# A ring of six value-page groups, partly requested by ScalarE, in the cached attention of a decoder step

### What is the reference?

```python
past = cache_kv[page_table, :, c].reshape(Bd, past_len, N_KV, HEAD_DIM)
...
p = masked_softmax(s.reshape(shp[0], shp[1], shp[2], shp[3], -1), mask).reshape(shp)
return jnp.einsum('bgzqkl,bgqkld->bgzqd', p.astype(q.dtype), vg)
```

### Which lines change?

The value groups of all sequences are numbered n = 4b + g, and group n lies in place n % 6 of a ring: the four old places and two new areas. A group from the sixth on waits until group n - 6 has been used, the fourth and fifth wait for the end of the prompt's attention. GpSimd requests the groups with n % 3 of 0 or 1, ScalarE those with n % 3 = 2, after its second copy of turned weights in each sequence (one group, in sequence 3 two). Each request of a group reads four page numbers into registers and issues four transfers.

```diff
+        VG = [vpg[:, 4 * r:4 * r + 4, :] for r in range(NGRP)] + [area(GF, 13696, 4, 256), area(SF, 6656, 4, 256)]
...
-        V_loaded = [sem(f"V_loaded{g}") for g in range(NGRP)]
+        V_loaded = [sem(f"V_loaded{r}") for r in range(6)]
...
+        def load_values(eng, n):
+            r = n % 6
+            if n < 6:
+                eng.wait_ge(m["p_out"], KT)
+            else:
+                eng.wait_ge(m["V_used"], n - 5)
+            _, ns = nc.values_load_multi_w_load_instructions(ptrow[0:1, 4 * n:4 * n + 4], engines=[eng.engine], min_val=0,
+                                                             max_val=NPOOL - 1)
+            for k, page in enumerate(ns):
+                src = cache[bass.ds(page, 1), :, 3, :, :].rearrange("a t g d -> t (a g d)")
+                eng.dma_start(VG[r][:, k, :], src).then_inc(V_loaded[r], 16)
...
-            for b in range(1, NB - 1):
-                for g in range(NGRP):
-                    pool.wait_ge(m["V_used"], NGRP * (b - 1) + g + 1)
-                    load_group(pool, b, g, 3, vpg, V_loaded[g])
+            for n in range(NGRP, NGRP * (NB - 1)):
+                if n % 3 != 2:
+                    load_values(pool, n)
...
-                    page = vpg if b < NB - 1 else kpg
+                    n = NGRP * b + g
+                    page = VG[n % 6] if b < NB - 1 else kpg[:, 4 * g:4 * g + 4, :]
...
-                        pe.wait_ge(V_loaded[g], 64 * b)
+                        pe.wait_ge(V_loaded[n % 6], 64 * (n // 6 + n % 6 // 4))
...
                 for i in range(6):
                     probs_out(b, i)
+                    if i == 1:
+                        for n in range(NGRP * b + 2, NGRP * b + 6):
+                            if n % 3 == 2 and NGRP <= n < NGRP * (NB - 1):
+                                load_values(act, n)
```

More of the change, by code:

```diff
@@ L971, in values @@
                     for k in range(4 * g, 4 * g + 4):
-                        mm = value(0, 7 + k, P, page[:, k, :], last=k == NPAGE - 1)
+                        mm = value(0, 7 + k, P, page[:, k - 4 * g, :], last=k == NPAGE - 1)
                     mm.then_inc(m["V_used"], 1)
```

### What does the profiler show before the change?

The page is one execution under the profiler, slowest core; times in us unless marked ns, Lnnn a source line. Parts: engine busy times, 40 slices in busy tenths (PEclk is TensorE's granted clock), DMA queues, the critical chain, the costliest instruction groups (busy, mean ns, idle before and its releaser), DMA issues.

```text
span 1706.4 us, 31569 instructions
## 1 busy us (share of the span) xinstructions
PE 1638.6 (96%) x11163; PEld 1515.7 (89%) x11163; DVE 1094.4 (64%) x2050; ACT 695.4 (41%) x1060; POOL 228.4 (13%) x339
## 2 busy tenths in 40 slices
PE   8999999899999969999999999999997988999997
PEld 7999999788788769999999999999765658999997
DVE  6666555688879777666555566655576565766644
ACT  5333343455555554333333333334464443433222
POOL 0000004054445300000000100000242540000000
PEclk9999999799999979999999999999798899999999
DMA  5445456143434543443458444345506983444342
GB/s 187 150 151 194 139 174 219 66 137 115 136 99 136 213 167 138 152 152 128 150 176 232 155 149 148 133 150 182 173 1 214 299 279 124 148 147 147 125 153 99
DMA packets 70999, 266.09 MB, mean 156 GB/s; under 512 B 11611, under 2 KB 32476, under 8 KB 55674
## 3 DMA queue, kind: packets, MB, share of 16 engines
q1 hardware_dynamic: 54378, 203.39, 34.7%
q0 software_dynamic: 16224, 57.48, 10.6%
q10 hardware_dynamic: 320, 4.19, 1.1%
HBM read 261.37 MB, written 12.64 MB: 161 GB/s over the span
## 4 chain that ended last, share of the span: by engine, by line
PE 90%; DVE 3%; issue 2%; ACT 2%; DMA 2%; POOLq 1%; POOL 0%; SPq 0%; DVEq 0%; ACTq 0%
PE PSA L564 25%; PE PSA L565 25%; PE PSA L566 25%; PE PSA L668 3%; PE PSA L948 2%; PE PSA L856 1%; PE PSA L896 1%; DMA G_f<-in_cache_kv 1%; PE PSA L916 1%; PE PSA L865 1%; PE PSA L883 1%; PE PSA L699 1%; PE PSA L698 1%; PE PSA L749 1%; POOLq L352 1%
## 5 line engine op out<-in xcount | busy, mean ns | idle before, releaser
L564 PE MATMUL PSA<-H_f32r,S_f32r 128*128 128x320 f32 (+1 forms) x2080 | 684.8, 329 | 18.5 <-DVE H_f32r L1583 9.6
L566 PE MATMUL PSA<-H_f32r,S_f32r 128*128 128x320 f32 (+1 forms) x2080 | 669.9, 322 | 0.0
L565 PE MATMUL PSA<-H_f32r,S_f32r 128*128 128x320 f32 x1824 | 566.6, 311 | 0.0
L1445 DVE TENSOR_TENSOR S_f32r<-W,S_f32r 128x2048 fp32r<-128x2048 f32 (+1 forms) x177 | 362.8, 2049 | 109.2 <-ACT S_f32r L1081 100.7
L564 PEld LDWEIGHTS PSA<-H_f32r,S_f32r 128*128 128x128 f32 x2080 | 395.2, 190 | 30.0 <-issue 17.5
L1081 ACT ACTIVATE S_f32r<-W 128x2048 fp32r<-128x2048 f32 (+1 forms) x177 | 303.3, 1714 | 254.7 <-PE PSA L566 254.2
L566 PEld LDWEIGHTS PSA<-H_f32r,S_f32r 128*128 128x128 f32 x2080 | 394.9, 190 | 12.0
L565 PEld LDWEIGHTS PSA<-H_f32r,S_f32r 128*128 128x128 f32 x1824 | 345.1, 189 | 0.5
L565 PE MATMUL PSA<-G_f32r,S_f32r 128*128 128x320 f32 (+1 forms) x960 | 321.2, 335 | 0.0
L1114 ACT ACTIVATE tmp<-tmp 128x320 f32<-128x320 f32 x96 | 45.3, 472 | 441.5 <-DVE tmp L1520 441.5
L564 PE MATMUL PSA<-G_f32r,S_f32r 128*128 128x320 f32 x704 | 218.1, 310 | 0.0
(11 more groups left out here) (249 smaller groups left out, 1411.0 us busy)
## 6 DMA issues: line engine op xcount, KB each, us to landing
W<-in_w_up SPq DMA_DIRECT2D x87, 1024.0 KB, 4.8
W<-in_w_down SPq DMA_DIRECT2D x64, 704.0 KB, 4.0
W<-in_w_pw SPq DMA_DIRECT2D x12, 1024.0 KB, 5.1
G_f<-in_cache_kv POOLq DMA_DIRECT2D x96, 128.0 KB, 4.6
G_f<-in_cache_keys SPq DMA_DIRECT2D x64, 128.0 KB, 3.3
W<-in_win_cache SPq DMA_DIRECT2D x16, 512.0 KB, 7.7
S_f<-in_cache_keys SPq DMA_DIRECT2D x64, 128.0 KB, 2.9
out_win_sample<-in_state_kv_win POOLq DMA_DIRECT2D x1, 8064.0 KB, 9.3
```

Of the source, the lines that this page charges most:

```text
L564: pe.matmul(out, w[0], x[0], start=start, stop=False)
L565: pe.matmul(out, w[0], x[1], start=False, stop=False)
L566: return pe.matmul(out, w[1], x[0], start=False, stop=stop)
L1445: dve.tensor_tensor(lo, raw, hi, ALU.subtract).then_inc(m["lo_ready"], 1)
```

### How fast was the old version?

| What | us |
|---|---|
| median of three runs | 1708.36 (1706.05 to 1710.19) |
| the profiled execution's own time | 1708.13 |
| its span in the profile | 1706.4 |
| TensorE busy | 1638.6 (96%) |
| ScalarE busy | 695.4 (41%) |
| GpSimd busy | 228.4 (13%) |
| start of the page scores of sequences 1 to 7 | 1293.87, 1309.05, 1329.97, 1345.15, 1366.18, 1381.37, 1401.95 |
| end of the last value products | 1422.3 |

### What happened to the run time?

New time over old: 1.0091, so slower.

The changed kernel took 1728.07 us (median of 8 runs, 1718.18 to 1733.94), the kernel before 1709.28 us (median of 8 runs, 1706.05 to 1719.85). The ratio is 1.0091, with a 95% interval of 1.0058 to 1.0124: slower by 0.9%. The profiled execution after has a span of 1726.2 us, 19.8 more than before.

A forecast was written before the change was run, and what follows sets the result against it. The prediction took TensorE to bound the kernel, in cached sequences only every other time. Minus 16.9 us of page waits and plus 20 us of idle time net plus 3, with about 4 us for the clock: 1715 us, range 1695 to 1730.

The forecast's parts named there:

- Waits for pages go, minus 16.9 us: Value products of the cached sequences: TensorE's waits for late value pages in three long sequences vanish, minus 16.9 us.
- ScalarE's asking becomes TensorE idle, plus 20 us: Between two evictions of turned probabilities: ScalarE's requests idle TensorE about 2.5 us a group, eight groups, plus 20 us.
- The clock, plus 4 us: Score products behind the seven new gaps: some gaps of about 2 us lower TensorE's clock, about 4 us added.
- the sum: Cached sequences: minus 16.9 us of waits, plus 20 us idle, net plus 3, then about 4 us for the clock.
- That the kernel would be slower: Whole kernel: slower by over 0.2%, chance 0.50; faster by over 0.2% had 0.36, within 0.2% had 0.14.
- The rival in which ScalarE's queue, the ring or its earlier transfers cost the time: Follow-up rivals, no chance given: ring or earlier transfers cost time, 1720 us or more; ScalarE's queue or transfers, 1715 to 1730.
- The forecast's strongest way to the other side: ScalarE's requests: about 1.3 us a group, no gap lowers the clock, gain 16.9 less 10, to 1701 us; no separate chance.

### Why was the prediction right, and which term was too small?

**The main cause.** ScalarE asks for a group of value pages between two copies that TensorE's turning waits for. That makes TensorE idle in seven places and lowers its clock through the scores behind each. With the same ring and GpSimd asking for everything, the cached sequences (from their first page scores to the projection behind them) took 134.1 us; with ScalarE's asking as in the change, 173.0 us: 38.9 us for eight groups. Against the 151.0 us of the kernel before, the ring itself gained 17.0, so 22.0 are left as loss in that stretch, and the timed medians differ by 18.8 us (1728.07 against 1709.28).

**Waits for pages go, minus 16.9 us: right.** In the kernel before every second stage (from one sequence's page scores to the next's) took 5.4 to 5.8 us longer than the 15.2 of the others, because GpSimd needs 3.7 us a group and could start only when the place was free. With the ring and GpSimd alone, all stages took 15.2 us and the whole kernel 1695.71 us, against 1714.78 for the kernel before in the same comparison, a ratio of 0.9876 (0.9831 to 0.9921). The forecast also counted on GpSimd being left with two thirds of the groups; with six places it was in time with all of them.

**ScalarE's asking becomes TensorE idle, plus 20 us: right in kind, a little low.** The forecast took 2.5 us a group from requests on SyncE (0.33 us) and the time GpSimd spends between groups (1.4 us). Measured: 2.51, 2.79, 3.20, 6.99, 2.67, 2.86 and 2.61 us of idle time, 23.6 in all, less six times 0.23 that is there anyway: 22.2 us. The reading of numbers added less than assumed (0.74 us behind the copy, in place of 1.4), the four requests more (1.9 to 2.9 us a group, in place of 1.3).

**The clock, plus 4 us: the term that failed.** The forecast let only some of the seven gaps lower the clock, from one row of the kernel before (slow products behind a wait of 1.90 us). All seven did. The scores behind them took 39.2 us where seven times 3.65 is 25.6, so 13.6 us, and six of the turnings 1.67 or 1.68 in place of 1.11, so 3.4 us: 17 us together. With 22.2 of idle time that makes 39.2, against the 38.9 measured between the two ways of asking. The forecast of 1715 us with 17 in place of 4 and 22 in place of 20 is 1730, where 1728.07 was measured; the range of 1695 to 1730 held it only at its end, by its width and not by the sum. That the kernel would be slower was given a chance of one half.

**That the asking fits elsewhere.** The rival in which ScalarE's queue, the ring or its earlier transfers cost the time is refuted by two runs, both to be compared with 1714.78 us for the kernel before. With the same requests spread one by one behind four copies, and the numbers read before the exponentials, the kernel took 1694.6 us and the clock stayed full. With a block put into the kernel before, as useless readings on ScalarE without a transfer and with the old ring of four, it took 1742.06 us. The forecast's strongest way to the other side, that ScalarE asks in about 1.3 us a group and the clock does not fall, did not come: the first copy behind a block started 2.7 to 3.3 us after the one before it had ended (7.1 in sequence 3), and the clock fell each time.

**What the sum overlooked.** The sum takes the waits off and then adds the gaps, and that comes out, since no wait was left in the changed kernel. But it credits the ring with what the gap does by itself: with a block of readings in the kernel before, which made stages of 20.6 to 26.1 us, no value product waited for a page although the ring had four places. GpSimd's 14.8 us for four groups fit into such a stage. The changed kernel's stages take 19.9 to 24.4 us, so its longer ring probably had nothing left to remove; the change with four places was not run.

### What carries over to other kernels?

Before a request for a transfer is put on a computing engine, look at who waits for that engine's next instruction: the same requests cost 39 us over eight groups in one block with the reading of their page numbers between two copies, and about 1 us one by one under the copies with the reading done earlier (135.2 against 134.1 us). A new gap on TensorE is to be priced twice, once as idle time and once as the slower clock behind it; here the second was 17 us to the first's 22. And if an engine is late only because its buffer comes free late, a deeper ring may be all it needs: GpSimd alone served it at 15.2 us a stage.

### What did the runs show that was not expected?

- A request on ScalarE overlaps the activation ahead of it: it started 0.14 us into a copy of 0.60 us and took 0.34 us, so one request for each copy was free, and two made TensorE wait 0.33 to 0.48 us. The Trainium skill ("DMA: Bandwidth & Descriptors", section "Issuing engines are not separate DMA queues") says that starting transfers from several engines saves only the sequencer's time, usually small beside the transfer. The trace agrees with the size for one (0.34 us, where landing took 4.3 to 7.1 us in the median of ScalarE's transfers); in the changed kernel it was just this small time, in a block, that cost most.
- A wait does not always lower the clock. With ScalarE asking after its last copy, TensorE waited 2.48 us for a page and the next 16 products took 1.09 us at the full clock; in the kernel before, behind a wait of 1.90 us, they took 1.98. In another sequence of the kernel before, 16 products behind a wait of 2.27 us took 1.09, and only those behind the next wait, of 1.32 us, took 1.97. So the length of the last wait alone doesn't tell it; what makes the difference was not tried.
- Reading four page numbers took 0.74 us on ScalarE between a copy's end and the requests, but four such readings in a row made a gap of 4.1 to 4.5 us. In a row they follow each other every 1.23 us: the 0.74 was only the part that showed behind a copy.
